# PEER block: U and V streamed once as dense split products for 320 tokens, rows gathered for the other 192

## The diff under test

Tokens 0 to 191 (`GT = 192`) take U and V rows by gathers, 192 gathers of 1 MB each (`ROWS`: 128 for block 0; 64 for half of block 1, whose two halves of 64 rows share a gather). Tokens 192 to 511 (`ND = 320`) take no gather at all:

- **U units.** 128 units `q`, one U tile (128 experts, 1 MB) each. SP loads the tile into one of 4 `raw`, ACT rounds it to `unit_h` in two halves (`unit_high`, 128x1024 each), the remainder `unit_l` is made in place, first half by DVE, second half by POOL (`unit_low`; the first 8 units wholly by POOL, since DVE still routes). PE multiplies with `three`: 16 x 3 fp32r matmuls of 320 columns (`u_unit`). ACT applies gelu from PSUM (`d_out`) and SP stores it in `d_dram` (0.16 MB).
- **Gate matrix.** For 4 tokens at a time (80 batches, one with each of the units 8 to 87) DVE makes two one-hot matrices of 128x128 for each token (8 tensor_scalar, `hot_batch`), PE multiplies them (4 float32 matmuls of 128 columns, `gate_batch`): a 128x128 matrix of gates over all experts. ACT copies it (`gate_out`), and SP stores each 4 batches (1 MB, `g_dram`).
- **V units.** 128 units again, each 8 x 128 experts by 256 columns of V (1024 pieces of 1 KB). Split as before. PE multiplies 2 x 8 x 3 fp32r matmuls of 320 columns (`v_unit`) with `a_hi`/`a_lo`, the split product of gate matrix and gelu, which DVE and ACT make for one expert tile at a time (`mix`, `mix_low`, 320 columns) out of `d_in` and `g_in` read back from DRAM. DVE adds the 2 results of 320 columns to `y_acc` (`add_out`).
- **Gathered rows.** POOL's queue holds, for each slot `s`, first `unit_low(s + 1, 1)`, then the gathers due: U rows at `U_SLOT` (192 over 114 slots), V rows at `V_SLOT` (192 over 119 slots), 4 buffers each, at most one kind at a time. DVE takes the dots, later multiplies and adds the V rows into `v_sum` (`add_row`); `diag` and PE's part of this work are gone.
- **Before PEER** the h2 stage turns `x2T` as well (`x2_tok`), and ACT issues two stores (`x2_dram` 2.6 MB, `x2t_dram` 2.1 MB) and one copy (0.5 MB) ahead of `keysT`; routing gets one more copy per head (`i12`).
- The loops over units are written out for SP, ACT, DVE and POOL; PE's stay loops.

The diff, cut to its core:

```diff
+GT = 192
+ND = S - GT
+ROWS = P + (GT - P)
+UNITS = KEYS
+AHEAD = 8
+TOKS, CH = 4, 16
+BATCHES, CHUNKS = ND // TOKS, ND // CH
+EG = 8
...
+U_SLOT = [9 + r * 114 // ROWS for r in range(ROWS)]
+V_SLOT = [128 + r * 119 // ROWS for r in range(ROWS)]
+MIX_SLOT = {n: UNITS - 4 + n // 2 for n in range(EG)}
...
@@ sync
+            v_units = a["v_emb"].rearrange("(g e p) (j c) -> g j p e c", e=EG, p=P, c=2 * P)
...
+            for s in range(UNITS):
+                sp.wait_ge(unit_done, 2 * s + 2)
+                load_unit(s + 4)
+                sp.wait_ge(gelu_d, s + 1)
+                sp.dma_start(d_dram[s], d_out[s % 2][:, :]).then_inc(d_sent[s % 2], 16)
...
@@ gpsimd
+            def unit_low(q, h):
+                pool.wait_ge(unit_hi, 2 * q + h + 1)
+                out, x, hi = half(unit_l[q % 4], q, h), half(raw[q % 4], q, h), high(q, h)
+                pool.tensor_tensor(out, x, hi.bitcast(F32), ALU.subtract).then_inc(unit_lo[h], 1)
...
+            def gather_u(r):
+                if r >= 4:
+                    pool.wait_ge(dot_done, r - 3)
...
+            for q in range(AHEAD):
+                unit_low(q, 0)
+                unit_low(q, 1)
+            pool.wait_ge(ids_ready, PH)
...
+            for s in range(AHEAD - 1, 2 * UNITS):
+                if s + 1 < 2 * UNITS:
+                    unit_low(s + 1, 1)
+                for r in range(ROWS):
+                    if U_SLOT[r] == s + 2:
+                        gather_u(r)
+                    if V_SLOT[r] == s + 2:
...
+                        gather_v(r)
@@ tensor
-            def dense(i, q):
...
-                for k in range(KC):
-                    last = mm(bank[4 + q % 4][:, 0:DT], ut_buf[q % 2][:, k * P:(k + 1) * P], h2T[:, k, :],
-                              start=k == 0, stop=k == KC - 1)
...
+            def u_unit(s, i, first=False):
+                if not first:
+                    pe.wait_ge(gelu_d, s - 1)
+                ps = bank[i % 2][:, 0:ND]
+                for h in range(2):
+                    pe.wait_ge(unit_lo[h], s + 1)
+                    for k in range(KC // 2):
+                        kk = h * (KC // 2) + k
+                        w = (unit_h[(2 * i + h) % 4][:, k * P:(k + 1) * P], unit_l[i][:, kk * P:(kk + 1) * P])
+                        last = three(ps, w, (h_hi[:, kk, GT:], h_lo[:, kk, GT:]), kk == 0, kk == KC - 1)
+                    last.then_inc(unit_done, 1)
...
+                for t in range(TOKS):
+                    last = mm(bank[2 + par][:, t * KEYS:(t + 1) * KEYS], one_hot[par][:, 0, t, :], one_hot[par][:, 1, t, :],
+                              start=True, stop=True)
...
+            def v_unit(u, i, first=False):
...
+                    ps = bank[4 + (2 * i + h) % 4][:, 0:ND]
+                    for e in range(EG):
...
+                        last = three(ps, w, (a_hi[par][:, e, :], a_lo[par][:, e, :]), e == 0, e == EG - 1)
+                    last.then_inc(unit_done, 1)
@@ scalar
+            act.dma_start(x2_dram[:, :, :], x2T[:, :, GT:]).then_inc(x2_spilled, 16)
+            act.dma_start(x2t_dram[:, :, :], x2_tok[:, :, :]).then_inc(x2t_spilled, 16)
+            act.dma_start(h2_tok[P // 2:, 1, :], h2_tok[0:P // 2, 1, :]).then_inc(h2_doubled, 16)
             act.dma_start(keysT[:, :, :], a["keysT"]).then_inc(keys_in, 16)
...
+            def unit_high(q, h):
+                if h == 0:
+                    act.wait_ge(unit_in[q % 4], 16 * (q // 4 + 1))
+                if 2 * q + h >= 4:
+                    act.wait_ge(unit_done, 2 * q + h - 3)
+                A(high(q, h), half(raw[q % 4], q, h), ACT.Copy).then_inc(unit_hi, 1)
...
@@ vector
+            for s in range(AHEAD - 1, 2 * UNITS):
+                u = s - UNITS
+                if s + 1 < 2 * UNITS:
+                    unit_low(s + 1)
...
+                        mix(n)
+                if u >= 1:
+                    add_out(u - 1, 0)
+                    add_out(u - 1, 1)
...
+                if 0 <= b < BATCHES:
+                    hot_batch(b)
+                for r in range(ROWS):
+                    if U_SLOT[r] == s:
+                        dot(r)
+                    if V_SLOT[r] == s:
+                        add_row(r)
...
```

More of the change, by code:

```diff
@@ L248, in build @@
[L248 to L255, removed]
@@ L479, in _ @@
[L479 to L486, removed]
-                    gather(a["v_emb"], v_buf, id_v[:, 1 - par, :], r, s - 1, v_in, row_added, ROW_CREDIT)
-            both(1, 1)
@@ new lines, in gate_batch @@
+            def gate_batch(b, par, first=False):
+                pe.wait_ge(hot_ready, b + 1)
+                if not first:
+                    pe.wait_ge(g_moved, b - 1)
+                for t in range(TOKS):
+                    last = mm(bank[2 + par][:, t * KEYS:(t + 1) * KEYS], one_hot[par][:, 0, t, :], one_hot[par][:, 1, t, :],
+                              start=True, stop=True)
+                last.then_inc(g_made, 1)
+            for s in range(AHEAD):
+                u_unit(s, s % 4, first=s < 2)
@@ new lines, in _ @@
+            pe.wait_ge(routed, PH)
+            for n in range(3):
+                for b in range(B0, TB):
+                    x = i12[:, n, b, :] if n < 2 else gates[:, b * PH * TOPK:(b + 1) * PH * TOPK]
+                    last = nc.tensor.transpose(bank[4 + n][:, (b - B0) * P:(b - B0 + 1) * P], x, ident[:, :])
+                last.then_inc(picks_turned, 1)
+            for i in range(4):
+                u_unit(AHEAD + i, i)
+                gate_batch(i, i % 2, first=i < 2)
+            with pe.Fori(AHEAD // 4 + 1, (AHEAD + BATCHES) // 4) as j:
+                for i in range(4):
+                    u_unit(4 * j + i, i)
+                    gate_batch(4 * j + (i - AHEAD), i % 2)
@@ new lines, in turn_out @@
+            def turn_out(m):
+                pe.wait_ge(y_added, 2 * (UNITS - EG + 2 * m + 2))
+                for n, (t, tw) in enumerate(DENSE_BLOCKS):
+                    if m:
+                        pe.wait_ge(y_ready, (m - 1) * NB + n + 1)
+                    for k in range(4):
+                        last = nc.tensor.transpose(bank[n][0:tw, k * P:(k + 1) * P], y_acc[:, 4 * m + k, t:t + tw], ident[:, :])
+                    last.then_inc(y_turned, 1)
+            for i in range(2 * EG):
+                v_unit(i, i, first=i < 2)
@@ L925, in _ @@
+            turn_out(3)
         @block.scalar
@@ L1215, in block_end @@
-            def block_end(t):
-                act.wait_ge(acc_full, t + 1)
-                for c in range(4):
-                    last = A(y_out[:, c * 512:(c + 1) * 512], bank[c][:, :], ACT.Copy)
-                last.then_inc(acc_free, 1)
-                act.wait_ge(acc_free, t + 2)
-                act.dma_start(a["out"][bass.ds(t * P, P), :], y_out[:, :]).then_inc(y_stored, 16)
-                act.wait_ge(y_stored, 16 * t + 16)
-            def gathered_step(s, i, tiles):
-                act.wait_ge(dot_done, s * TOPK + TOPK + DOT_CREDIT)
-                A(acts[:, i, :], dots[:, i, :], ACT.Gelu).then_inc(gelu_done, 1)
-                weights(s, i, tiles)
@@ L1251, in _ @@
+            for n, (t, tw) in enumerate(DENSE_BLOCKS):
+                act.wait_ge(y_turned, 3 * NB + n + 1)
+                A(y_out[3 * NB + n][0:tw, :], bank[n][0:tw, :], ACT.Copy).then_inc(y_ready, 1)
         @block.vector
@@ L1622, in row_step, with unit_low @@
[L1622 to L1645 removed]
+            def unit_low(q):
+                dve.wait_ge(unit_hi, 2 * q + 1)
+                tt(half(unit_l[q % 4], q, 0), half(raw[q % 4], q, 0), high(q, 0).bitcast(F32),
+                   ALU.subtract).then_inc(unit_lo[0], 1)
```

583 lines of the change are left out of this document (323 added, 260 removed).

## The computation

```
q = (hb @ w_pq).reshape(TB, PEER_HEADS, 2, PEER_HALF)
s = einsum('thpd,hpnd->thpn', q, sub_keys);   top_s, top_i = lax.top_k(s, 16)
cand_s = top_s[:, :, 0, :, None] + top_s[:, :, 1, None, :]         # 256 for each token and head
best_s, best_j = lax.top_k(cand_s, 16)
ids  = (top_i[.., 0, :, None] * 128 + top_i[.., 1, None, :]) at best_j
gate = softmax(best_s)
act  = gelu(einsum('td,thkd->thk', hb, u_emb[ids]))
x    = x + einsum('thk,thkd->td', gate * act, v_emb[ids])
```

## The kernel as it stood

| | us |
|---|---|
| median of 3 runs | 5214.67 (5214.03 to 5215.6) |
| profiled execution, first to last instruction (span) | 5207.0 |
| what lies around the span (median less span) | 7.7 |
| start of the first dense PEER matmul | 2446.5 |
| span from there to the end | 2760.5 |

### One profiled run, no edit

How to read it: one execution, slowest core, us unless ns; L and a number is a source line. 1 busy time by engine, 2 the same in 40 slices (tenths; PEclk the granted TensorE clock), 3 DMA queues, 4 the chain that set the end, 5 groups by cost and what they waited for, 6 DMA issues and landing times.

```text
span 5207.0 us, 47087 instructions
## 1 busy us (share of the span) xinstructions
PE 4524.3 (87%) x16462; PEld 3034.0 (58%) x16462; DVE 2295.3 (44%) x2562; ACT 673.5 (13%) x1411; POOL 2514.7 (48%) x1302
## 2 busy tenths in 40 slices
PE   6799789879879889755899999989999988887887
PEld 4567567657747767544666666666666643333333
DVE  4657667467576630699533333323333301111111
ACT  2321121131121110200000000000000010001000
POOL 4546537627636567541433333323333335665664
PEclk9899899989989989877899999999999999999999
DMA  2111212202111142110999999989999977887888
GB/s 107 57 49 65 81 39 75 81 25 81 65 57 58 64 151 91 65 40 34 396 412 382 398 391 391 389 338 393 390 390 390 391 261 272 307 295 283 294 304 292
DMA packets 179810, 1125.41 MB, mean 216 GB/s; under 512 B 27552, under 2 KB 44896, under 8 KB 45152
## 3 DMA queue, kind: packets, MB, share of 16 engines
q0 software_dynamic: 118784, 805.50, 40.9%
q1 hardware_dynamic: 58752, 300.17, 15.4%
q10 hardware_dynamic: 2144, 17.89, 0.9%
HBM read 1098.31 MB, written 25.17 MB: 216 GB/s over the span
## 4 chain that ended last, share of the span: by engine, by line
PE 62%; DVE 18%; DMA 7%; issue 6%; POOL 4%; ACT 2%; SPq 0%; DVEq 0%; POOLq 0%; ACTq 0%; PEldq 0%
PE bank L890 20%; PE bank L868 16%; PE bank L547 6%; PE bank L550 6%; PE bank L551 6%; DMA v_buf<-in_v_emb,id_v 5%; POOL dots L506 2%; DVE kf L1423 2%; DVE qf L1424 2%; POOL v_buf L474 2%; PE bank L667 1%; PE bank L741 1%; PE bank L665 1%; DVE zb L1394 1%; DVE n_t L1263 1%
## 5 line engine op out<-in xcount | busy, mean ns | idle before, releaser
L890 PE MATMUL bank<-v_buf,diag 128*128 128x512 f32 x3584 | 1631.7, 610 | 169.7 <-DMA v_buf<-in_v_emb,id_v 167.0
L890 PEld LDWEIGHTS bank<-v_buf,diag 128*128 128x128 f32 x3584 | 688.9, 195 | 1040.4 <-issue 833.1
L474 POOL DMA_INDIRECT v_buf<-in_v_emb,id_v x512 | 594.7, 1161 | 1310.4 <-PE bank L890 1025.2
L457 POOL TENSOR_TENSOR w_hi<-w_raw,ones 128x2048 fp32r<-128x2048 f32 x137 | 635.0, 4635 | 1057.3 <-PE bank L547 570.0
L1589 DVE CUSTOM_DVE_ANT_0 u_buf<-u_buf,h_cur 128x2048 f32<-128x2048 f32 x256 | 584.8, 2293 | 868.1 <-DMA u_buf<-in_u_emb,id_u 867.7
L868 PE MATMUL bank<-h2T,ut_buf 128*128 128x256 f32 x4096 | 914.4, 382 | 18.6 <-DMA ut_buf<-in_uT_tiles 18.6
L868 PEld LDWEIGHTS bank<-h2T,ut_buf 128*128 128x128 f32 x4096 | 786.5, 192 | 177.0 <-issue 76.7
L547 PE MATMUL bank<-h_hi,w_hi 128*128 128x512 f32 x1680 | 671.5, 400 | 102.3 <-DVE h_lo L1300 48.4
L460 POOL TENSOR_TENSOR w_lo<-w_raw,w_hi 128x2048 fp32r<-128x2048 f32 x137 | 680.2, 4965 | 10.8
L550 PE MATMUL bank<-h_lo,w_hi 128*128 128x512 f32 x1680 | 662.8, 395 | 0.0
L551 PE MATMUL bank<-h_hi,w_lo 128*128 128x512 f32 x1680 | 662.0, 394 | 0.0
(11 more groups left out here) (248 smaller groups left out, 3530.1 us busy)
## 6 DMA issues: line engine op xcount, KB each, us to landing
w_raw<-in_w_tiles SPq DMA_DIRECT2D x137, 1024.0 KB, 4.8
ut_buf<-in_uT_tiles SPq DMA_DIRECT2D x128, 1024.0 KB, 8.4
a_scratch<-a_out SPq DMA_DIRECT2D x128, 128.0 KB, 7.4
v_buf<-in_v_emb,id_v POOLq DMA_INDIRECT x512, 7.6
x_in<-in_xT SPq DMA_DIRECT2D x4, 1024.0 KB, 8.3
m_scratch<-merged ACTq DMA_DIRECT2D x4, 1024.0 KB, 9.0
m_raw<-m_scratch ACTq DMA_DIRECT2D x4, 1024.0 KB, 7.9
x2T<-in_xT ACTq DMA_DIRECT2D x1, 4096.0 KB, 12.1
```

What stands on the lines that cost most here:

```text
L457: pool.tensor_tensor(w_hi[buf][:, :].rearrange("p (k n) -> p k n", n=P), w_raw[buf][:, :].rearrange("p (k n) -> p k n", n=P), times_one, A ...
L474: pool.indirect_dma_start(buf[r % 4][:, :], None, table, bass.IndirectOffsetOnAxis(which[:, r:r + 1], 0)).then_inc(landed[r % 4], 16)
L890: last = mm(bank[c][:, :], diag[:, r % 4, :], v_buf[r % 4][:, c * 512:(c + 1) * 512], start=False, stop=True, skip_group_check=True)
```

## Expected

Transfers were taken to bound the new slots at 353 GB/s: start 2520, U 1020 + 43, turn 10, V 1035 + 64, end 10 make 4702, plus 7.7: 4710 us. The range leaving out about 2 in 10 was 4500 to 5080.

## Measured

Faster: a run takes 9.6% less time than it did.

| | before | after |
|---|---|---|
| median, us | 5214.35 (5212.15 to 5215.6, 4 runs) | 4715.43 (4710.51 to 4723.78, 4 runs) |
| ratio | 1 | **0.9045**, 95% interval 0.9032 to 0.9058 |
| span of the profiled execution, us | 5207.0 | 4709.3 |

The account below looks back on a forecast made before the run.

Parts of the forecast that it names:

- The price of PE: fp32r matmuls of 320 columns take 0.147 us each, a unit of 48 takes 7.06, a gate batch 1.0.
- The way in: Before the units: ACT's three copies ahead of `keysT` delay the first unit by 12 us; the loop starts at 2520.
- The slots: In the unit loops: 8.95 us a U slot and 8.7 a V slot, at 353 GB/s.
- DMA is therefore the longest of the four: In U and V slots transfers take longest, 3.16 and 3.07 MB each, with DVE and PE right below.
- DVE against POOL: Two-input DVE operations wait for POOL's to end: at most 2.3 us a slot, half (1.2) taken; DVE 8.0 and 7.9.
- DVE operations of 1024 columns above 2.4 us and DVE busy all the time: Sign in the profile after that the forecast is wrong and the port shared by DVE and POOL binds.
- DVE becomes the bound: Rival: full 2.3 us of waiting, slots 9.1 and 9.0 at most, 4763 us; within the main case's 0.50.
- DMA stays full: Rival: U and V loops keep 384 to 400 GB/s, 4470 to 4540 us in all; chance 0.18 (4460 to 4590).
- Row loop: Rival: the four row buffers bind at 290 GB/s as from 4240 on, 5159 us; chance 0.24 (4850 to 5200).
- Slower: Rival: row buffer circle above 26 us, slots above the break-even 11.0 us, for example 5275 us; chance 0.06.
- The change doesn't do what it says: Rival: PE's 320 columns cost what 512 do (0.2265 us), 5362 us; within the 0.06 for slower.
- The clock: Granted clock of 0.95 expected with PE busy 0.8 to 0.9 of a slot; the 5% fit beside the transfers.

Follow-up runs that it names:

- e1: Kernel after with DVE's dots and weighted row sums on 1024 of 2048 columns, all transfers kept: 4540 us, ratio 0.8703.
- e2: Kernel after with each gather fetching 4 KB of a row in place of 8 KB, DVE using it twice: 4709 us, ratio 0.9023.
- e3: Kernel after with POOL subtracting only 128 of its 1024 columns from unit 8 on: 4531 us, ratio 0.8686.
- e4: Kernel after with DVE doing both halves of the subtraction from unit 8 on, POOL none, nothing left out: 4536 us, ratio 0.8695.
- e10: e6 with gate matrix loads issued one slot earlier and V laid out in 8 KB pieces: 4457 us, ratio 0.8549.
- e6: e4 with the `keysT` load issued ahead of the two stores and the copy: 4516 us, ratio 0.8658.
- e8: e6 with V laid out in pieces of 8 KB in place of 1 KB, same bytes: 4510 us, ratio 0.8648.

## Afterwards

### Why the prediction was right

**The price of PE: right.** 0.1465 us a matmul against 0.147, 7.03 us a unit; a gate batch 0.8 against 1.0.

**The way in: right in its sum.** First matmul of a unit 2455.4 against 2458.5. `keysT` was issued 5.2 us later than before (2117.4 against 2112.2) and landed after 14.1 us in place of 4.7, so 14.6 later in all; ACT's issue took 1.4 us as against 0.3. The first score came 14.2 us later (2154.8 against 2140.6), the last 8.7 (2449.9 against 2441.2), and the first unit 8.9 where 12 had been put in; what made up the rest on the way is open. The first batch's one-hots start at 2515.5, the loop was put at 2520.

**The slots: right in number, wrong in cause.** The step that failed is "DMA is therefore the longest of the four", and with it the rate of 353 GB/s as what sets a slot. The kernel after did run at 342 to 357 GB/s, but because DVE asked for no more: with less DVE work the same bytes went at 409 (e1), with fewer bytes the time stayed (e2). What holds is the paragraph on DVE against POOL, with its *worst* case in place of the half that I took: a wait of about a whole POOL subtraction in nearly every slot. DVE meets it each time since it is never idle in the batch slots (720 of 720 us), and the wait falls on whatever it runs then. For that reason the sign named for it ("DVE operations of 1024 columns above 2.4 us and DVE busy all the time") came only in its second half: the 1024 columns took 1213 and 2063 ns in the mean, and the rest of the wait was in other instructions. The rival "DVE becomes the bound" gave 9.1 and 9.0 us; V has 9.05. Batch slots have (3230.3 - 2515.5) / 319 x 4 = 8.96 us: 320 first one-hots, 4 to a slot.

**The terms of the sum.** From the loop's start to V's first weight load (3535.8): forecast 1063 + 10 of turn, measured about 1020. The 40 units behind the last batch took (3535.8 - 3232) / 40 = 7.6 us each, where 34 of them had been given 8.95 like the rest: without the one-hots no engine is far ahead, all of DMA, PE and POOL are near full (window 3250 to 3450). From there to the end: forecast 1035 + 64 + 10 and what is left of the turn, about 1110; measured 4709.3 - 3535.8 = 1173.5, of which 20 are DVE's idle time at the turn and 9.05 in place of 8.7 makes 42. The two errors are of opposite sign and nearly equal; that the median fell within 6 us of the forecast is their luck.

**The rivals.** *DMA stays full* (4464 to 4540) is what e1, e3 and e4 reached once POOL's subtraction or half of DVE's row work was gone: 4531 to 4540. *Row loop*: DVE hardly waited for rows (19.7 us in all of U); it did not bind. *Slower*: the break-even slot of 11.0 us was not near. *The change doesn't do what it says* (320 columns at the price of 512): refuted by 0.1465.

**The clock.** The forecast expected 0.95 at PE's 0.8 to 0.9. The U window with PE at 0.90 has 1.00, the V window with 0.86 has 0.94: right for V, too low for U.

**What stays open.** In e10 V still has PE at 0.92 and DVE at 0.97 with the DMA share at 1.00; which of the three would give most was not tried, nor was the clock's part in V. The written-out code was not priced by any run: DVE busy 720 of 720 us leaves no room for stalls of its own fetch there.

### What to carry to other kernels

Before sharing work between VectorE and GpSimd, price the wait as well as the work: here GpSimd's 2.4 us per slot saved VectorE 1.1 us and cost it about 2.3, and taking the work back gave 3.9%. A DMA share near 1 does not prove that the transfers bind; ask who waits for a landing, and halve the bytes or the work beside them to see (here 4709 against 4715 us with half of the rows' bytes). And when several resources are close, a single repair shows little: the early load and the long pieces gave 0.4 and 0.1 points alone and 1.1 together.

### What the runs showed of the hardware

- A VectorE tensor_scalar with one tensor as input and 128 columns (0.27 to 0.34 us alone) took 3.05 us beside a GpSimd subtraction of 2.43 us, and ended 0.1 us behind it. The rows of before showed it for two-input operations only.
- With V's tiles in 1 KB pieces beside gathered rows of 8 KB the DMA engines had share 1.00 at 360 GB/s in e6; with the tiles in 8 KB pieces, 0.96 at 372 in e8 in the same window. U, with tiles and rows in 8 KB pieces, had 1.00 at 408 in e4 (2525 to 3000).
- A GpSimd gather's own time is 0.94 us at best, and 2.22 us where a VectorE dot product and then a subtraction run beside it (2705.43, 2715.61). In the slots without batches its mean was 2.70 us in the kernel after and 1.56 in e4, where the subtraction is gone; whether the dot products or the subtractions lengthen it no run separates.
- Behind 10.2 us without a matmul the granted clock was 0.50, and fp32r matmuls of 320 columns started 0.267 us apart in place of 0.1465 (e6, 3784 to 3794).
